# Where ScalarE copies the next gate weights in the mixing of block 2: behind both sigmoids, or each half ahead of one

## The diff under test

In ScalarE's loop over rounds 1 to 6 of the mixing, the two copies of the next gate weights no longer stand behind both sigmoids. The copy of half e now stands ahead of the sigmoid of gate half e. Rounds 0 and 7 are as they were, and no other engine's program is touched.

```diff
-            def gate_pair(m, behind=2):
+            def gate_pair(m, behind=2, n=None):
                 for e in range(2):
+                    if n is not None:
+                        ahead(n, (MIX2 + 1) % 2, [e])
                     wait_apart(evacuated, 2 * MIX2 + 4 * m + behind + 1 + e)
                     act.activation(gates[:, e, :], gates[:, e, :], ACT.Sigmoid,
                                    bias=col("b_in", 18 + KC * e + m)).then_inc(gate_done, 1)
...
             with act.Fori(1, KC - 1) as i:
                 ahead(MIX2 + 2 * i, MIX2 % 2)
-                gate_pair(i)
-                ahead(MIX2 + 1 + 2 * i, (MIX2 + 1) % 2)
+                gate_pair(i, n=MIX2 + 1 + 2 * i)
```

## What the kernel has to compute

```python
xn = rms_norm_2(h, mix_norm[l])
proj = jnp.einsum("bsd,dp->bsp", xn, w_in[l]) + b_in[l]
q, k, v, cb, cc, cx, ga, gc = jnp.split(proj, splits, axis=-1)
attn = sliding_window_attention(q, k, v, sinks[l])
conv = cb * causal_depthwise_conv(cc * cx, conv_w[l])
merged = (jax.nn.sigmoid(ga) * jnp.einsum("bsc,cd->bsd", attn, w_attn_branch[l])
          + jax.nn.sigmoid(gc) * jnp.einsum("bsc,cd->bsd", conv, w_conv_branch[l]))
h = h + jnp.einsum("bsd,de->bse", merged, w_out[l])
```

## Where the time went without the edit

| | before |
|---|---|
| median of three executions | 1224.56 us |
| the profiled execution's own time | 1225.08 us |
| its span in the profile | 1223.3 us |
| TensorE matmuls (PE) busy | 1206.3 us, 99% |
| VectorE (DVE) busy | 592.7 us, 48% |
| GpSimd (POOL) busy | 548.6 us, 45% |
| ScalarE (ACT) busy | 483.1 us, 39% |
| granted TensorE clock | 0.999 of full |

### Its profile

One profiled execution on the slowest core, in us unless ns is written; L12 is line 12 of the kernel. 1 busy time (PEld: TensorE's weight loads), 2 busy tenths in 40 slices (PEclk: granted clock), 3 DMA queues, 4 the chain that ended last, 5 costly groups with the idle time before them and its releaser, 6 DMA issues.

```text
span 1223.3 us, 16808 instructions
## 1 busy us (share of the span) xinstructions
PE 1206.3 (99%) x5720; PEld 985.8 (81%) x5720; DVE 592.7 (48%) x862; ACT 483.1 (39%) x717; POOL 548.6 (45%) x312
## 2 busy tenths in 40 slices
PE   7999999999999999999999999999999999999998
PEld 5776788888888888888777877888888888888888
DVE  5547865332133313384487323276677136632652
ACT  5335544442132222344466333244455234422434
POOL 4823143444444444455323555564355444444433
PEclk9999999999999999999999999999999999999999
DMA  8422122333333332234320322443233333333221
GB/s 230 125 69 69 36 87 86 103 103 100 90 103 90 99 104 81 78 99 121 87 61 27 104 70 84 120 138 104 87 100 101 93 98 89 103 104 94 82 65 70
DMA packets 219091, 114.77 MB, mean 94 GB/s; under 512 B 4171, under 2 KB 216865, under 8 KB 219041
## 3 DMA queue, kind: packets, MB, share of 16 engines
q1 hardware_dynamic: 219025, 114.10, 32.1%
q10 hardware_dynamic: 16, 0.00, 0.0%
HBM read 111.99 MB, written 2.10 MB: 93 GB/s over the span
## 4 chain that ended last, share of the span: by engine, by line
issue 44%; PE 31%; POOL 19%; ACT 2%; DVE 2%; POOLq 0%; DMA 0%; DVEq 0%; ACTq 0%; SPq 0%
PE ps L1313 27%; POOL w_lo L543 19%; PE ps L1626 3%; ACT w_hi L629 1%; DVE mid L1153 1%; DVE mid L1163 0%; DMA mid<-in_x 0%; ACT mid L767 0%; DVE mid L882 0%; POOL w_lo L562 0%; PE ps L1617 0%; DVE rs L904 0%; POOLq L604 0%; ACT mid L764 0%; POOLq L541 0%
## 5 line engine op out<-in xcount | busy, mean ns | idle before, releaser
L543 POOL TENSOR_TENSOR w_lo<-w_stage,w_hi 128x1024 fp32r<-128x1024 f32 x216 | 528.0, 2453 | 644.9 <-ACT w_hi L629 644.9
L1313 PE MATMUL ps<-h_hi,w_hi 128*128 128x512 f32 x1104 | 436.8, 396 | 2.7 <-POOL w_lo L562 1.6
L1313 PE MATMUL ps<-h_hi,w_lo 128*128 128x512 f32 x1104 | 430.7, 390 | 0.0
L1313 PE MATMUL ps<-h_lo,w_hi 128*128 128x512 f32 x1104 | 430.4, 390 | 0.0
L629 ACT ACTIVATE w_hi<-w_stage 128x1024 fp32r<-128x1024 f32 x216 | 225.2, 1056 | 371.2 <-PE ps L1313 365.7
L1313 PEld LDWEIGHTS ps<-h_hi,w_hi 128*128 128x128 f32 x1104 | 207.6, 188 | 55.6 <-issue 11.1
L1313 PEld LDWEIGHTS ps<-h_hi,w_lo 128*128 128x128 f32 x1104 | 207.6, 188 | 44.0
L1313 PEld LDWEIGHTS ps<-h_lo,w_hi 128*128 128x128 f32 x1104 | 207.8, 188 | 43.0 <-issue 1.2
L882 DVE TENSOR_TENSOR mid<-ps,rs 128x512 f32<-128x512 f32 x130 | 88.1, 686 | 234.3 <-PE ps L1313 234.3
L1313 PE MATMUL ps<-g_hi,w_hi 128*128 128x512 f32 x496 | 194.5, 392 | 0.5 <-DVE g_lo L1165 0.5
L1313 PE MATMUL ps<-g_lo,w_hi 128*128 128x512 f32 x496 | 193.0, 389 | 0.0
(11 more groups left out here) (169 smaller groups left out, 788.1 us busy)
## 6 DMA issues: line engine op xcount, KB each, us to landing
w_stage<-in_w_up SPq DMA_DIRECT2D x66, 512.0 KB, 3.8
w_stage<-in_w_in SPq DMA_DIRECT2D x48, 512.0 KB, 3.9
w_stage<-in_w_down SPq DMA_DIRECT2D x32, 512.0 KB, 3.8
w_stage<-in_w_gate SPq DMA_DIRECT2D x22, 512.0 KB, 3.8
w_stage<-in_w_out SPq DMA_DIRECT2D x16, 512.0 KB, 3.8
w_stage<-in_w_down SPq DMA_DIRECT2D x16, 384.0 KB, 3.3
mid<-in_x SPq DMA_DIRECT2D x8, 256.0 KB, 5.8
w_stage<-in_w_attn_branch SPq DMA_DIRECT2D x8, 256.0 KB, 2.8
```

The source lines that it names most:

```text
L543: pool.tensor_tensor(w_lo[:, s, c], w_stage[:, s, c], low_of(w_hi[:, s, c]), ALU.subtract).then_inc(w_lo_ready, 1)
L1313: ins = pe.matmul(bank(par if banks is None else banks, m), a, b, start=first and i == 0, stop=last and i == 2)
```

## Forecast, written ahead of the run

The prediction took TensorE to bound the mixing almost everywhere, waiting there only for GpSimd's `w_lo`. Removing 6 x 0.45 to 0.47 = about 2.8 us gave 1224.56 - 2.8 = 1221.8 us, range 1220.7 to 1223.2.

## Measured

New time over old: 0.9972, so close to no change.

The changed kernel took 1222.02 us (median of 10 executions, 1220.9 to 1222.84) against 1225.1 us before (10 executions, 1223.69 to 1225.84). The ratio is 0.9972, 95% interval 0.9962 to 0.9983: a gain of 0.28% by the ratio, and of 3.1 us, 0.25%, between the medians. The interval leaves no doubt that the time fell, but its near end is a gain of 0.17%, so it isn't shown that the gain is over the 0.2% that the prediction names as the bound between faster and same; by that bound the result is the same.

A forecast was written before the change was run, and what follows sets the result against it.

The forecast's parts named there:

- the bound between faster and same: Whole kernel: a change in time of 0.2% divides faster from same; the forecast gain was 0.23%.
- two likely classes: Whole kernel: faster at 0.57 and same at 0.41, with slower at 0.02.
- TensorE bounds the mixing and waits only for `w_lo`, six times: Mixing: TensorE bounds it almost everywhere, with six short waits for GpSimd's `w_lo`, one at a gate panel's start in rounds 2 to 7.
- A round loses about 0.45 us: Mixing round on TensorE: 16.79 us, where 72 matmuls at the pitch need 16.34 us; only 0.18 us is marked as waiting.
- The sum: Six rounds of the mixing: 6 x 0.45 to 0.47 = about 2.8 us removed, nothing added on TensorE's path.
- The slow restart: TensorE at the gate panel's start: matmuls behind the gap restart slowly, so a round loses 0.45 us, more than 0.18 us.
- The chain: Behind TensorE's gap: second gate half out of PSUM, sigmoid at 742.09, half 0's copy at 742.72, GpSimd's pass 743.84 to 746.64.
- Half 1 is wanted 5.4 us after half 0: Next gate weights: TensorE wants half 1 5.4 us after half 0, and the copy of half 1 moves earlier too.
- The lead would be some 7 us: Start of the next gate panel: `w_lo` of half 0 ready near 739.5, some 7 us before TensorE asks.
- The second sigmoid starts 0.2 us later and the merge has slack: ScalarE in a round: second sigmoid perhaps 0.2 us later, felt only by VectorE's merge, which has slack.
- The strongest way to slower: Mixing: sigmoids behind copies of about 1 us hold up merge and PSUM; six rounds lose 6.0 us, 1227.8 us; slower 0.02.

## Looking back

### Why the prediction was right

The prediction was 1221.8 us (1220.7 to 1223.2), the measured median 1222.02 us. Of its two likely classes it put faster (by over 0.2%) at 0.57 and same at 0.41; the measured interval, a gain of 0.17 to 0.38%, reaches inside that bound, so the likelier class isn't established. **The main cause of the gain** is that `w_lo` of half 0 of the next gate weights is no longer late at the seam between branch and gate panel: TensorE lost 0.49 us there in each of six rounds, 2.93 us by the two traces, and loses nothing now. Moving the copy of half 0 alone took the kernel from 1224.9 to 1221.77 us and the round to the same 16.32 us, the gain of the whole change.

Point by point:

- *TensorE bounds the mixing and waits only for `w_lo`, six times.* Right: the six waits are gone in the trace after, and no other took their place in the mixing.
- *A round loses about 0.45 us, more than the 0.18 us that is marked as a wait.* Right, and slightly small: the rounds are 16.81 us before and 16.32 us after, 0.49 us. The prediction counted 16.79 us from one pair of starts and 16.34 us from a rounded pitch; over five rounds each is read to 0.01 us. The sum, 6 x 0.45 to 0.47 = 2.7 to 2.8 us, was 2.93 us; the 0.47 has no working behind it. The slow restart, its only reason for the difference to 0.18 us, is the smaller half. The mark counts from the end of the last matmul's record (746.20 + 0.39 = 746.59) to the start of the next (746.77), but matmuls overlap, and at the pitch the next was due at 746.43. So TensorE was 0.34 us late, and only the other 0.15 us are the restart.
- *The chain is the second gate half out of PSUM (its take-in), sigmoid, copy, GpSimd's pass.* Right but incomplete. The pass was entered at its measured 2.80 us without asking why it was longer than the usual 2.40. With the copies left where they were and VectorE's add held back until the pass was over, the pass took 2.41 us and the kernel 1222.97 us: by its trace 0.40 of the 0.49 us a round hang on that 0.4 us (16.41 us a round; 1.9 us between the medians). The lateness had two conditions, a late copy and an add in the pass's way, and lifting either one removes most or all of it.
- *Half 1 is wanted 5.4 us after half 0, and its copy moves earlier too.* Right, but the move of half 1 brought nothing: with its copy left behind both sigmoids the gain was the same, though its pass then took 2.80 us.
- *The lead would be some 7 us.* Right in size (7.1 us), but not needed: with both copies held until the second gate half was done, and only put ahead of its sigmoid, the lead was about 1.5 us and the kernel took 1221.32 us.
- *The second sigmoid starts 0.2 us later and the merge has slack.* The sigmoid is 0.06 us later against the take-in (0.97 us behind it, 0.91 before). That it would be felt nowhere is right for TensorE; for VectorE it missed something larger. Two operations of the merge now meet GpSimd's passes and take 2.39 and 2.67 us instead of 0.69, 22.1 us more in six rounds. The subtractions of `g_lo` behind the loop (L1263, L1264 after) take 4.2 us less, 6.8 instead of 11.0; those two make up nearly all of VectorE's 17.7 us more of busy time. The slack swallows it: VectorE still idles 2.25 us before the next gate half, where it idled 5.24.
- *The strongest way to slower, TensorE held up by the merge at 1 us a round, 1227.8 us:* did not happen; the last branch take-in of the round ends at 746.36 + 1.29 = 747.65, ahead of the next gate take-in at 749.90.

The time came out right as the main step was sound: a gap of one engine, repeated six times, closed by having its supply ready in time. That it came out within 0.2 us is in part luck: the prediction started from 1224.56 us, the median of three executions, where ten gave 1225.1 us, and this hid a gain that was 0.3 us larger than its sum (3.1 us between the medians).

### What to carry to other kernels

When the limiting engine waits a fraction of a microsecond at every round, read the cost from the period of the round, not from the marked wait: here 0.18 us marked was 0.49 us lost, since the mark leaves out 0.16 us in which the matmuls would have overlapped, and the slow restart adds 0.15 us. Put the copy that feeds the next panel ahead of work that only feeds a merge with slack. And ask of every link in a tight chain whether it has its usual length: the one at 2.80 instead of 2.40 us had another engine in its way, whose operation could be moved as well.

### What the runs showed of the hardware

A VectorE operation that reads two operands in SBUF and GpSimd's pass held each other up here, and whichever started first kept its length or nearly so. Before, VectorE's add is such an operation and starts 0.16 us ahead of the pass of GpSimd, which begins at 743.84 (timeline of VectorE before):

```profile
743.68 0.69 DVE L1258 TENSOR_TENSOR mid<-mid 128x512 f32 x1
744.80 0.69 DVE L1247 COPY mid<-ps 128x512 f32<-128x512 f32 x1 [0.43 <-DVE mid L1258]
```

The add keeps its 0.69 us and the pass grows to 2.80. With the add made to wait for the end of the pass, and nothing else changed, the pass took 2.41 us. The copy at 744.80, which reads PSUM, runs inside the pass in its 0.69 us. After the change the order is turned round (timeline of VectorE after, then the last pass of GpSimd in that round; the two passes before it run from 740.16 to 742.57 and from 742.88 to 745.37):

```profile
740.72 2.39 DVE L1257 TENSOR_TENSOR mid<-mid 128x512 f32<-128x512 f32 x1 [0.41 <-ACT mid L829]
743.26 2.67 DVE L1259 TENSOR_TENSOR mid<-mid 128x512 f32 x1
```

```profile
745.60 2.59 POOL L543 TENSOR_TENSOR w_lo<-w_stage,w_hi 128x1024 fp32r<-128x1024 f32 x1 [0.23 <-ACT w_hi L629]
```

Each operation ends 0.54 to 0.56 us after the pass that it met (743.11 and 745.93): it seems to stand still for the whole pass and then to do its work. The pass that was first keeps 2.41 us. The next two each start before the VectorE operation ahead of them has ended, by 0.23 and 0.33 us, and take 2.49 and 2.59 us; before the change the add still had 0.53 us to run, and the pass took 2.80. In all three the pass is longer than 2.40 us by that overlap less about 0.14 us. The Trainium skill, SBUF — State Buffer, "Who interferes with whom", says this as a rule: a VectorE instruction with two SBUF inputs contends with a GpSimd instruction that reads SBUF, the port pair that the two share is an exclusive lock, and the order of issue decides which of them blocks; a VectorE instruction with at most one SBUF input, outside the 2-port performance modes, doesn't contend. This case's traces agree, with 2.80 against 2.40 us for the pass that comes second, 2.39 and 2.67 against 0.69 us for the VectorE operation that comes second, and 0.69 us for the one that reads PSUM.

The other number is the price of a gap on TensorE. Before, where `w_lo` came too late for the next matmul to follow at the pitch, that matmul started 0.13 us after the end of the pass (746.64 to 746.77), and the one behind it 0.33 us later instead of 0.227:

```profile
747.10 0.39 PE L1313 MATMUL ps<-h_lo,w_hi 128*128 128x512 f32 x1
```

With the add held back the pass ended at 745.29, 0.17 us before the first gate matmul's turn. That matmul wasn't late at all (745.46), yet the next start was 0.28 us behind it, and the round stayed 0.09 us over 16.32.
